# Order and queue of the first input blocks, and matmul order of the latent projection, in an encoder trunk on eight cores

**Profile.** One profiled execution on the slowest core, in us unless ns is written; L12 is line 12 of the kernel. 1 busy time (PEld: TensorE's weight loads), 2 busy tenths in 40 slices (PEclk: granted clock), 3 DMA queues, 4 the chain that ended last, 5 costly groups with the idle time before them and its releaser, 6 DMA issues.

```text
span 2453.1 us, 45626 instructions; the slowest of 8 cores (2449.5 to 2453.1 us)
## 1 busy us (share of the span) xinstructions
PE 2393.8 (98%) x18100; PEld 1585.7 (65%) x18100; DVE 1235.4 (50%) x2162; ACT 989.4 (40%) x1457; POOL 137.2 (6%) x228
## 2 busy tenths in 40 slices
PE   6999998999999999999999999999999999999997
PEld 2444455777777777666666666666666666666665
DVE  5655574444444444353333335764466356636655
ACT  3425674887888876121112247220122012102223
POOL 0000011000000000000000000000000000000002
PEclk9999999999999999999999999999999999999999
DMA  9513222000002003375657631555445444555443
GB/s 236 142 29 52 36 51 46 9 9 9 6 6 34 9 6 53 68 124 81 125 94 163 114 52 19 78 83 81 64 76 91 65 74 74 86 92 76 74 78 138
DMA packets 39375, 171.92 MB, mean 70 GB/s; under 512 B 3840, under 2 KB 11392, under 8 KB 30976
## 3 DMA queue, kind: packets, MB, share of 16 engines
q0 software_dynamic: 29376, 131.94, 34.6%
q1 hardware_dynamic: 9792, 37.07, 4.7%
HBM read 292.53 MB, written 8.39 MB: 123 GB/s over the span
## 4 chain that ended last, share of the span: by engine, by line
PE 95%; DMA 2%; DVE 2%; issue 1%; ACT 0%; POOL 0%; DVEq 0%; ACTq 0%; POOLq 0%
PE ps L793 25%; PE ps L805 13%; PE ps L671 9%; PE ps L613 8%; PE ps L465 7%; PE ps L586 5%; PE ps L690 5%; PE ps L678 5%; PE ps L426 4%; PE ps L594 2%; PE ps L596 2%; DMA wdva<-wflat 2%; PE ps L396 2%; PE ps L529 1%; PE ps L558 1%; PE ps L702 1%
## 5 line engine op out<-in xcount | busy, mean ns | idle before, releaser
L793 PE MATMUL ps<-h,wslg 128*128 128x342 bf16 (+1 forms) x4224 | 615.8, 308 | 0.0
L793 PEld LDWEIGHTS ps<-h,wslg 128*128 128x128 bf16 x4224 | 409.8, 97 | 205.0
L974 ACT ACTIVATE pT<-ps 128x768 bf16<-128x768 f32 (+1 forms) x576 | 418.0, 739 | 79.1 <-PE ps L596 41.4
L1096 ACT ACTIVATE cbuf<-ubuf,cst 128x1025 f32<-128x1025 f32 x88 | 109.3, 1242 | 550.9 <-DVE ubuf L1128 550.9
L805 PE MATMUL ps<-aT,wslg 128*128 128x342 bf16 (+3 forms) x1848 | 270.0, 308 | 0.0
L805 PEld LDWEIGHTS ps<-aT,wslg 128*128 128x128 bf16 x1848 | 179.1, 97 | 89.7
L671 PE MATMUL ps<-hA,wslg 128*128 128x342 bf16 (+1 forms) x1440 | 224.2, 308 | 0.0
L613 PE MATMUL ps<-dv,pT 128*128 128x129 bf16 (+1 forms) x2304 | 194.9, 220 | 0.8 <-DVE om L1394 0.2
L613 PEld LDWEIGHTS ps<-dv,pT 128*128 128x128 bf16 (+1 forms) x2304 | 157.4, 105 | 43.7 <-issue 10.6
L671 PEld LDWEIGHTS ps<-hA,wslg 128*128 128x128 bf16 x1440 | 139.6, 97 | 69.4
L586 PE MATMUL ps<-dqm,dk 128*128 128x384 bf16 (+1 forms) x768 | 175.3, 310 | 6.0 <-DVE cqn L1306 3.8
(11 more groups left out here) (239 smaller groups left out, 2797.2 us busy)
## 6 DMA issues: line engine op xcount, KB each, us to landing
wslg<-wflat POOLq DMA_DIRECT2D x103, 512.0 KB, 5.7
wslg<-wflat POOLq DMA_DIRECT2D x23, 1024.0 KB, 13.0
wslg<-wflat POOLq DMA_DIRECT2D x28, 704.0 KB, 7.0
xst<-xkv SPq DMA_DIRECT2D x16, 1024.0 KB, 8.1
wsl<-wflat POOLq DMA_DIRECT2D x11, 1024.0 KB, 8.5
xa<-xq SPq DMA_DIRECT2D x2, 2050.0 KB, 18.9
xb<-xq SPq DMA_DIRECT2D x2, 2050.0 KB, 16.1
wxkv<-wflat POOLq DMA_DIRECT2D x4, 1024.0 KB, 20.6
```

What stands on the lines that cost most here:

```text
L793: m = pe.matmul(ps[:, b, 0:n], lhsT=wv[:, kc, :], rhs=h3[:, kc, c0:c0 + n], start=kc == 0, stop=kc == KC - 1)
L974: act.activation(out=pT[:, u % 4, :, 0:n], in_=ps[:, u % 2 * 2:u % 2 * 2 + 2, 0:n], func=AF.Exp, scale=float(64.0 ** -0.5 if kind == "d" e ...
```

**Old kernel.**

| | before |
|---|---|
| time, median of 3 | 2455.06 us |
| profiled execution | 2454.62 us, span 2453.1 us (core 4) |
| TensorE busy | 2393.8 us, 98% of the span |
| VectorE, ScalarE busy | 1235.4 us, 989.4 us |
| granted clock, mean of a core | 0.994 to 0.995 |
| DMA share, 10 to 50 us | 1.02 to 1.03 |
| latents of block 0 / 1 / 2 / 3, first start to last end | 16.00 to 39.49 / 56.85 to 70.86 / 85.59 to 107.09 / 121.82 to 137.61 us |
| last start of an `h` of block 1 | 61.2 us |
| granted clock, 84 to 94 and 94 to 118 us | 0.88 and 0.91 |

**Computes.**

```python
def hybrid_mixer(h, ...):                       # h = rms_norm(x, g_mix_norm)
    z = h @ w_in                                # 2048 x 8256
    c_q, c_kv, k_pe, dq, dk, dv, gate_logits = jnp.split(z, _in_split_points(), axis=-1)
    kv = (rms_norm(c_kv, g_kv_norm) @ w_ukv)    # latents: 512 columns
    ...
    dv = dv.reshape(b, s, DIFF_HEADS, DIFF_V_DIM)   # 1024 columns
    ...
x = x + hybrid_mixer(...)
x = x + memory_cross_attention(...)
x = x + conv_ffn(...)
return rms_norm(x, g_final)
```

**Modification.**

`x(0, 2)` and `x(0, 3)` are issued by GpSimd ahead of `ckv` 2 and `ckv` 3, and all four inputs of block 1 by GpSimd after `dva` 3, with the waits for their buffers. SyncE keeps `x(0, 0)`, `x(0, 1)` and blocks 2 and 3; its wait for `dva` 1 goes. Every block's latents run with `kc` outer. On VectorE the first four `h` of block 2 come ahead of the norm's factors of block 1 (`x_roots(1)`) and the output of its latents (`ckv_out(1)`).

```diff
+    def x_in(blk, i):
+        return (XW if blk == 1 or (blk, i) in ((0, 2), (0, 3)) else XP)[x_slot(blk, i)]
+    def x_before(blk, i):
+        order = [(b, j) for b in range(4) for j in range(4)]
+        return next((e for e in reversed(order[:blk * 4 + i]) if x_slot(*e) == x_slot(blk, i)), None)
...
-            def ckv_tiles(blk, chunk_first):
+            def ckv_tiles(blk):
...
-                order = [(kc, cc) for kc in range(KC) for cc in range(4)] if chunk_first else [(kc, cc) for cc in range(4) for kc in range(KC)]
-                for kc, cc in order:
+                for kc, cc in itertools.product(range(KC), range(4)):
...
-                ckv_tiles(blk, blk == 1)
+                ckv_tiles(blk)
...
             x_block(1)
+            x_block(2, 0, 2)
             x_roots(1)
             ckv_out(1)
-            x_block(2)
+            x_block(2, 2)
...
+            def x_load(blk, i):
+                x = x_slot(blk, i)
+                if x_before(blk, i):
+                    b0, i0 = x_before(blk, i)
+                    ow.wait_ge(DVE.sem, DVE.at("h", b0, i0 * 4 + 3))
+                    ow.wait_ge(ACT.sem, ACT.at("x_sq", b0, i0 * 2 + 1))
+                pool.dma_start(out=xst[x][:].rearrange("p k t -> p (k t)"), in_=xkv_d[blk, i]).then_inc(XW[x].sem, XW[x].up(blk, i))
+
             for name, place, nk, n, s, tile in loads:
+                if name == ("ckv", 2):
+                    x_load(0, 2)
+                if name == ("ckv", 3):
+                    x_load(0, 3)
+                if name == ("dvb",):
+                    for i in range(4):
+                        x_load(1, i)
...
-            for blk in range(4):
-                for i in range(4):
...
-                    if (blk, i) == (1, 1):
-                        w = slot_of["dva", 1][2]
-                        sw.wait_ge(w.sem, w.at("dva", 1))
-                    sp.dma_start(out=xst[x][:].rearrange("p k t -> p (k t)"), in_=xkv_d[blk, i]).then_inc(XP[x].sem, XP[x].up(blk, i))
+            for blk, i in ((0, 0), (0, 1), *itertools.product((2, 3), range(4))):
...
+                sp.dma_start(out=xst[x][:].rearrange("p k t -> p (k t)"), in_=xkv_d[blk, i]).then_inc(arrived.sem, arrived.up(blk, i))
```

More of the change, by code:

```diff
@@ L1 @@
+import itertools
 import math
@@ L200, in _program @@
     XP = [signal("x_in%d" % i, 16) for i in range(5)]
+    XW = [signal("x_in_beside_weights%d" % i, 16) for i in range(5)]
     WCKV = [signal("ckv_weights_in%d" % i, 16) for i in range(4)]
@@ L434, in dv_tile @@
                     dv_part(half, tc, b, kc)
-            ckv_tiles(0, True)
+            ckv_tiles(0)
             x_sum(0)
@@ L846, in x_squares @@
                 s = x_slot(blk, j // 2)
-                aw.wait_ge(XP[s].sem, XP[s].at(blk, j // 2))
+                arrived = x_in(blk, j // 2)
+                aw.wait_ge(arrived.sem, arrived.at(blk, j // 2))
                 if blk * 8 + j > 3:
@@ L1181, in x_block @@
                         s = x_slot(blk, j // 2)
-                        vw.wait_ge(XP[s].sem, XP[s].at(blk, j // 2))
+                        arrived = x_in(blk, j // 2)
+                        vw.wait_ge(arrived.sem, arrived.at(blk, j // 2))
                         for a in range(2):
@@ L1655, in _ @@
             sp.dma_start(out=cst[:], in_=cst_d[:, :]).then_inc(CST.sem, CST.up("cst"))
-            in_slot = {}
-            for blk in range(4):
-                for i in range(4):
[L1659 to L1664, removed]
-                    if (blk, i) == (1, 1):
-                        w = slot_of["dva", 1][2]
-                        sw.wait_ge(w.sem, w.at("dva", 1))
-                    sp.dma_start(out=xst[x][:].rearrange("p k t -> p (k t)"), in_=xkv_d[blk, i]).then_inc(XP[x].sem, XP[x].up(blk, i))
+            for blk, i in ((0, 0), (0, 1), *itertools.product((2, 3), range(4))):
+                x, arrived = x_slot(blk, i), x_in(blk, i)
+                if x_before(blk, i):
+                    b0, i0 = x_before(blk, i)
+                    sw.wait_ge(DVE.sem, DVE.at("h", b0, i0 * 4 + 3))
+                    sw.wait_ge(ACT.sem, ACT.at("x_sq", b0, i0 * 2 + 1))
+                sp.dma_start(out=xst[x][:].rearrange("p k t -> p (k t)"), in_=xkv_d[blk, i]).then_inc(arrived.sem, arrived.up(blk, i))
             sw.wait_ge(MM.sem, MM.at("ckv", 3, 3))
```

**Forecast.** First-stage bounds: DMA until about 60 us, then TensorE's chunk order in blocks 2 and 3; TensorE itself from 150 us. Gains of 5.5 + 7.5 + 1.8 = 14.8 us, less about 1 for a clock dip, gave 2441 us, range 2434 to 2449.

**After the run.** About level: a run takes 0.47% less time than it did.

After the change the kernel takes 2444.33 us (median of 10 executions), against 2456.09 us for the kernel before beside it (median of 10). The ratio is 0.9953, with a 95% interval of 0.9942 to 0.9965: 11.5 us saved, 8.6 to 14.2.

A forecast was written before the change was run, and what follows sets the result against it.

The forecast's parts named there:

- The terms for blocks 2 and 3: Latents of blocks 2 and 3 with chunks outer: about 7.5 us gained in block 2 and 1.8 us in block 3.
- the term for blocks 0 and 1: Input and weight transfers in order of use: block 1's latents end near 65 us instead of 70.9, 5.5 us gained.
- the four `h` made earlier: Block 2's latents: four h made earlier and 0.86 us of matmuls after each h; VectorE keeps up, about 7.5 us gained.
- the 7.5 us: Gain in block 2's latents, 21.5 us against 14.0; 2.3 us of it is lower clock and may not all return.
- The price of a transfer: DMA in blocks 0 and 1: an input of 1 MB costs 3.3 us, and its queue hardly changes that, only the order.
- a clock dip: Allowance of about 1 us taken off the summed gain of 14.8 us, with no place in the kernel given.
- the 5.5 us: Gain by the end of block 1's latents, with block 0 over near 51 instead of 57 us.
- the estimate of "about 60 us": Block 1's last input, the 16th transfer or the 17th if x(2, 0) cuts in, comes at about 60 us.

**Why the prediction came near, and which of its terms was wrong.**

**The main cause of the gain is the matmul order in blocks 2 and 3.** With it alone in the kernel before, the kernel took 0.9964 of its time, 8.8 us less; with the new queues and transfer order alone it took 0.9990, 2.5 us less; with all of the change 0.9953, 11.5 us less. The forecast was 2441 us with a range of 2434 to 2449, and 14.8 us of gain less 1; the measured time is 2444.3 us. The terms for blocks 2 and 3 held, and the term for blocks 0 and 1 was 3.8 us too large. That the time still fell inside the range is due to the width of the range, not to the mechanism of that term.

**Blocks 2 and 3: right.** The prediction took 21.5 and 15.8 us for their latents and put 14.0 us in their place, 9.3 us in all. Both measure 13.98 us after, and block 2's did so with the matmul order alone too: the four `h` made earlier, which the prediction also named, were not needed for it. With column groups outer, TensorE has one matmul of 0.22 us for each chunk that VectorE makes in about 1 us, so it waits in the first group; with chunks outer it has 0.87 us of work per chunk and starts with VectorE some 1.7 us ahead (84.8 against 86.5 us on core 2 of the kernel with the matmul order alone), which is enough for 16 chunks. This cleared 3.8 us of waits for `h` in block 2 and 1.2 us in block 3 and, with them, the stretch at a lower clock that followed: after the waits of 84 to 94 us the granted clock of core 4 was 0.66 for 90 to 100 us before the change, and on core 5 after it was 1.00 there. The part of the 7.5 us that the prediction put down to the lower clock, and thought might not return, did return; it called it 2.3 us, but 50 matmuls at 262 instead of 219 ns make 2.1.

**The price of a transfer: right.** The prediction said that the queue of an input hardly changes its cost. The six moved inputs took 3.25 us each on the software queue, against 3.3 us on the hardware queue.

**Blocks 0 and 1: the step that failed.** The prediction put block 0's end near 51 us, because the weights would land by 44 to 46 us, and 5.5 us of gain at the end of block 1's latents (its own end times, 65 against 70.9 us, make 5.9). The weights came in time: value tiles 0 to 2 ran through to 48.5 us. But block 0 ended at 53.7 to 58.0 us, and the gain was 1.7 us on average. The step followed DMA and TensorE and left out ScalarE's program, where the squares of `x(1, 0)` stand ahead of the output of value tile 0. Once `x(1, 0)` came behind the weights, at 47.6 to 48.9 us, the output of a tile that was ready had to wait for the squares of an input that it doesn't need (2.0 us of work, begun only when the input had landed), and TensorE waited 2.0 to 3.1 us for the bank. With that output moved ahead of the squares, the wait measured 0.50 us on every core and block 1 started 2.3 us earlier. The same edit in the kernel before, where the wait was 0.50 us already, left it at 0.50 us and the time at a ratio of 0.9995. That ScalarE takes its instructions in order is said by the Trainium skill, page "TensorE: Matmul & The Clock Gate", section "Architectural detail: the array is 16× 32×32, not 1× 128×128": "ACT/DVE are strict FIFO". ScalarE's timeline here agrees: idle for 3.31 us with that output next but two in its list.

**What the wait cost beyond itself.** On two of the eight cores the granted clock fell behind it: core 5 was at 0.56 in 50 to 56 us, and 16 matmuls took 6.50 us for 3.61; core 4 was at 0.72, and they took 5.30. These were 2.9 and 1.7 us more, and core 5 became the slowest core, which the metric counts. The prediction took off 1 us for a clock dip without saying where; these dips come to 0.6 us on the average of the eight cores. That the size fits is luck, as the wait ahead of them was not foreseen.

**Was the rest of the 5.5 us there to be had?** Only in part. With ScalarE's output moved ahead, block 0 ended at 52.1 to 53.3 us and not near 51. Its last wait for a transfer ended at 31 to 32 us, before the last quarter of the latents. What set the end from there on was not the landing of the value weights. It was TensorE's own work, the 0.50 us for the bank, and either a lower clock in that last quarter (16 matmuls in 5.30 instead of 3.62 us, on five cores) or a wait of up to 1.85 us for VectorE's sum. On cores 4 to 7 that kernel started block 1 2.7 us earlier than the kernel after, gave 1.0 us back in the wait for VectorE's sums of squares, whose last input landed as late as 60.4 us, and kept 1.7 us up to 140 us. On cores 0 to 3 a lower clock took the gain away (block 1's latents at 14.8 to 15.1 us instead of 14.0), and as the slowest core counts, the time stayed within the noise of the kernel after. Where the clock held, the inputs of block 1 and VectorE's work behind them are the next bound, as the estimate of "about 60 us" for the last of them said, but the prediction counted only the last quarter of matmuls behind it, and not the 8 us of `h` and sums that VectorE still had to do.

**What to carry to other kernels.**

When a transfer is moved back in a queue, look for every engine that has it in its program, and at what stands behind it in that list: work that is ready waits with it. Where a matmul loop consumes chunks as another engine makes them, put the chunk outermost, so that each arrival brings enough matmuls to cover the making of the next (here 0.87 us of matmuls for a chunk of about 1 us, with a lead of some chunks for the rest); that alone was three quarters of the gain here. Read the same wait on every core: here it cost six cores 2 us, and the slowest one 6 us with the lower clock behind it.

**What the runs showed of the hardware that was not expected.**

A lower clock without an idle TensorE. With ScalarE's output moved ahead in the kernel after, core 2 had no wait in blocks 2 and 3, and still its block 3 latents took 14.85 us. Core 2 by stretches of 2 us (stretch, its length, busy us of TensorE with the number of instructions, then of weight loads, VectorE, ScalarE and GpSimd, the granted clock, DMA share, GB/s):

```profile
114.00:116.00 2.00, 2.00 (x11) 0.89 (x10) 2.00 (x4) 1.89 (x2) 0.00 (x0) 1.00 0.91 139
116.00:118.00 2.00, 2.00 (x9) 0.84 (x8) 2.00 (x4) 1.06 (x1) 0.00 (x0) 0.84 1.11 164
118.00:120.00 2.00, 2.00 (x9) 0.87 (x8) 1.79 (x3) 0.00 (x0) 0.00 (x0) 0.81 1.00 147
```

For 116 to 122 us the granted clock of cores 0 to 3, which share a die, was 0.83 to 0.85 in that kernel, while cores 4 to 7 stayed at 1.00. With the matmul order alone, the same four cores fell to 0.88 to 0.96 between 116 and 128 us. This level lies between the two of 1.2 and 2.4 GHz (0.50 and 1.00); it came with TensorE busy throughout, on cores of one die at the same time, and cost 0.6 to 1.1 us for 64 matmuls. The kernel before shows 1.00 on all cores in 116 to 128 us, and so does the profiled execution after.

It was not always the whole die. In the first of these kernels cores 2 and 3 alone were at 0.85 in 92 to 98 us, and with the matmul order alone the same two in 62 to 68 us. Nor does it need the new order of matmuls: in the kernel before with ScalarE's output moved, cores 0 to 3 were at 0.85 to 0.90 in 62 to 68 us. So these runs don't show that denser work brings it.

The Trainium skill tells of a limit that takes a whole die to 13/16 of the clock under dense matmuls, in "TensorE: Matmul & The Clock Gate", section "Seeing it yourself"; 13/16 is the 0.81 of the last row. The page has it hold while the load lasts. Here TensorE stayed as busy, and the clock of all four cores was back at 0.99 to 1.00 in 122 to 128 us, so either the limit comes and goes, or this is another; which of the two was not tested.
